# C tiles ahead of B tiles in the projection of a Mamba-2 mixer, and an earlier tanh of the first x tile

## The diff under test

The four C units come ahead of the four B units, in the weights and on every engine. The step sizes are computed two tiles later in program order (at the third to fifth tile), the cumulative sums stay ahead of the seventh tile, and their rows are kept and stored at the eighth. The B tiles take the PSUM banks that the C tiles had, and the other way round. After the tiles, ScalarE runs tanh of x tile 0 directly behind the exponentials, ahead of the fourth copy of B and of the z side; VectorE masks all four products of C and B behind the eviction of x tile 0 and gates that tile ahead of the fourth mask and of the z tile.

```diff
--- before.py
+++ after.py
@@ -95,7 +95,7 @@
 
 
 
-STAGES = (("gu0", 2 * NF, NK), ("down0", NK, NF), ("dt", 1, NK), ("b", GROUPS, NK), ("c", GROUPS, NK), ("xz", 2 * NX, NK),
+STAGES = (("gu0", 2 * NF, NK), ("down0", NK, NF), ("dt", 1, NK), ("c", GROUPS, NK), ("b", GROUPS, NK), ("xz", 2 * NX, NK),
           ("out", NK, NX), ("gu1", 2 * NF, NK), ("down1", NK, NF), ("kv", 4, NK))
 
 BLOCK = 512
@@ -128,10 +128,10 @@
                 banks.append(3 if i % 2 else 0)
             elif name == "dt":
                 banks.append(4)
-            elif name == "c":
+            elif name == "b":
                 banks.append((6, 7, 2, 1)[i])
             else:
-                banks.append(i % (4 if name == "b" else 6))
+                banks.append(i % (4 if name == "c" else 6))
             before.append(last.get(banks[-1], -1) + 1)
             last[banks[-1]] = len(banks) - 1
     tile["end"] = len(banks)
@@ -188,6 +188,9 @@
 
 
 GROUP_NORMS = tuple(4 * g + 4 for g in range(GROUPS - 1))
+
+
+B_C = [NX + (c + GROUPS) % (2 * GROUPS) for c in range(2 * GROUPS)]
 
 
 NORM = {"gu0": 0, "dt": 1, "gu1": 2, "kv": 3}
@@ -615,7 +618,7 @@
                 if g >= 2:
                     pe.wait_ge(cb_kept, g - 1)
                 else:
-                    pe.wait_ge(evicted, TILE["c"] + 1 + 2 * g)
+                    pe.wait_ge(evicted, TILE["b"] + 1 + 2 * g)
                 for i, c in enumerate(TILES):
                     done = pe.transpose(bank[6][:, i * P:(i + 1) * P], BT[:, g, c:c + P], ident)
                 done.then_inc(b_turned, 1)
@@ -686,14 +689,14 @@
                 dt_unit()
                 norm(NORM["dt"], 0)
                 for i in range(GROUPS):
-                    if i == 1:
+                    if i == 2:
                         turn_dt()
-                    split_unit(PLAN["b"] + i, TILE["b"] + i, 0, x_parts, ALL, True, True)
+                    split_unit(PLAN["c"] + i, TILE["c"] + i, 0, x_parts, C_COLS, True, True)
                 pe.wait_ge(rstd_ready, NORM["dt"] + 1)
                 for i in range(GROUPS):
                     if i == 2:
                         cumulate()
-                    split_unit(PLAN["c"] + i, TILE["c"] + i, 0, x_parts, C_COLS, True, True)
+                    split_unit(PLAN["b"] + i, TILE["b"] + i, 0, x_parts, ALL, True, True)
                 n, m = PLAN["xz"], TILE["xz"]
                 for part in range(2):
                     half_unit(n, m, part)
@@ -1073,7 +1076,7 @@
                     act.wait_ge(h_step, 7 * (p - 2) + 7)
                 if p == 0:
                     act.wait_ge(cum_kept, 2)
-                    act.wait_ge(evicted, TILE["c"] + 4)
+                    act.wait_ge(evicted, TILE["b"] + 4)
                 for h in range(2):
                     for v, (c0, c1) in enumerate(((0, CUT), (CUT, NL))):
                         done = act.activation(e[:, h, c0:c1], a[:, h, c0:c1], ACT.Relu, bias=acol[:, v, 2 * p + h:2 * p + h + 1], scale=-1.0)
@@ -1127,30 +1130,31 @@
                 split_hi(PLAN["dt"] + NSPLIT)
                 act.wait_ge(conv_prm, 1)
                 for c in range(2 * GROUPS):
-                    i0 = 0 if c < GROUPS else LATE
+                    i0 = LATE if c < GROUPS else 0
                     if c < 7:
-                        split_hi(PLAN["b"] + c + NSPLIT)
-                    if c == 6:
+                        split_hi(PLAN["c"] + c + NSPLIT)
+                    if c == 7:
                         keep_rows_of_sums()
-                    first_tap(c, NX + c, TILE["b"] + c, i0)
-                    if c >= 6:
-                        keep_b(c - 6)
+                    first_tap(c, B_C[c], TILE["c"] + c, i0)
                     if c == 0:
+                        act.preload_act_table_set("exp_and_others")
+                    if c == 2:
                         softplus(0)
-                    if c == 1:
+                    if c == 3:
                         act.preload_act_table_set("natural_log_exp_and_others")
                         softplus(1)
-                    if c < 2:
                         act.preload_act_table_set("exp_and_others")
                     conv_act(c, i0)
                 keep_cumulated()
                 n, m = PLAN["xz"], TILE["xz"]
+                keep_b(0)
+                keep_b(1)
+                first_tap(conv_of(0), 0, m)
                 keep_b(2)
-                first_tap(conv_of(0), 0, m)
                 exponentials(0)
+                conv_act(conv_of(0))
                 keep_b(3)
                 z_side(0)
-                conv_act(conv_of(0))
                 split_hi(n - 1 + NSPLIT)
                 z_act(0)
                 for g in range(GROUPS):
@@ -1591,30 +1595,29 @@
                 dve.wait_ge(mixer_loaded, 48)
 
                 def b_c_gate(c):
-                    conv_gate(c, BT[:, c, :] if c < GROUPS else CT[:, c - GROUPS, :], 0 if c < GROUPS else LATE)
+                    conv_gate(c, CT[:, c, :] if c < GROUPS else BT[:, c - GROUPS, :], LATE if c < GROUPS else 0)
                 for c in range(2 * GROUPS):
-                    dve.wait_ge(units_done, PLAN["b"] + c + 1)
-                    conv_in(c, NX + c, TILE["b"] + c, c >= GROUPS)
+                    dve.wait_ge(units_done, PLAN["c"] + c + 1)
+                    conv_in(c, B_C[c], TILE["c"] + c, c < GROUPS)
                     if c:
                         b_c_gate(c - 1)
-                    if c < 3:
-                        softplus(c)
-                    if c == 7:
-                        mask_cb(0)
-                    later_taps(c, NX + c, 0 if c < GROUPS else LATE)
+                    if c in (2, 3, 4):
+                        softplus(c - 2)
+                    later_taps(c, B_C[c], LATE if c < GROUPS else 0)
                     if c < 7:
-                        split_lo(PLAN["b"] + c + NSPLIT)
-                mask_cb(1)
+                        split_lo(PLAN["c"] + c + NSPLIT)
                 b_c_gate(2 * GROUPS - 1)
                 n, m = PLAN["xz"], TILE["xz"]
                 dve.wait_ge(units_done, n + 1)
                 conv_in(conv_of(0), 0, m)
+                mask_cb(0)
                 end_weights()
+                later_taps(conv_of(0), 0)
+                mask_cb(1)
                 mask_cb(2)
-                later_taps(conv_of(0), 0)
+                conv_gate(conv_of(0), xs[0])
                 mask_cb(3)
                 evict_z(0)
-                conv_gate(conv_of(0), xs[0])
                 z_gate(0)
                 weighted(0)
                 masked_decays(0, 0)
@@ -1897,8 +1900,8 @@
                     pool.memset(b[:, 0:3], 0.0).then_inc(cleared, 1)
                 pool.wait_ge(mixer_loaded, 48)
                 for c in range(2 * GROUPS):
-                    keep_rows(c, NX + c, TILE["b"] + c)
-                    if c == 6:
+                    keep_rows(c, B_C[c], TILE["c"] + c)
+                    if c == 7:
                         pool.wait_ge(cum_kept, 1)
                         pool.dma_start(cum_rows, arow[:]).then_inc(rows_stored, 16)
                 pool.wait_ge(rows_stored, 16)
@@ -2055,7 +2058,7 @@
     head_order = np.arange(QH).reshape(KVH // 2, 2, G).transpose(2, 0, 1).reshape(-1)
     weights = np.concatenate([
         gate_up_units(I["ffn1_w_gu"][0]), units(I["ffn1_w_down"][0]),
-        wdt, units(w_in[:, 2 * D_INNER:conv_end]),
+        wdt, np.roll(units(w_in[:, 2 * D_INNER:conv_end]), GROUPS, 0),
         in_turn(units(w_in[:, D_INNER:2 * D_INNER]), units(w_in[:, :D_INNER])),
         units(I["ssm_w_out"][0])[[NX // UNIT * i + a for i, a in OUT_ORDER]],
         gate_up_units(I["ffn2_w_gu"][0]), units(I["ffn2_w_down"][0]), units(I["w_kv"]),
```

## The program it belongs to

```python
proj = h @ w_in
z, xbc, dt_raw = proj[..., :D_INNER], proj[..., D_INNER:D_INNER + CONV_DIM], proj[..., D_INNER + CONV_DIM:]
xin = jnp.concatenate([conv0, xbc], axis=1)
xc = jax.nn.silu(conv_b + sum(xin[:, k:k + L] * conv_w[k] for k in range(CONV_WIDTH)))
# xc holds x (2048 features), then B (4 groups of 128), then C (4 groups of 128)
dt = jax.nn.softplus(dt_raw + dt_bias)
acs = jnp.cumsum(dt * a, axis=2)                     # inside chunks of 128
cb = jnp.einsum('bctgn,bcsgn->bcgts', cm, bm)
y_diag = jnp.einsum('bcgrts,bcsgrp->bctgrp', cb * decay, x * dt)
# plus the states of earlier chunks, the gate silu(z), a group norm and w_out
```

## The kernel as it stood

| | before |
|---|---|
| median of 3 runs | 1052.82 us (1051.76 to 1053.1) |
| profiled execution | 1052.24 us |
| its span (slowest core, 7) | 1050.5 us; all cores 1044.7 to 1050.5 |
| TensorE matmul busy | 1025.9 us (98%) |
| VectorE busy | 751.0 us (71%) |
| ScalarE busy | 605.1 us (58%) |
| chain that ended last | PE 88%, DVE 5%, DMA 3%, ACT 3%, issue 1% |
| granted clock, mean by core | 0.996 to 1.000 |

### One profiled run, no edit

How to read it: one execution, slowest core, us unless ns; L and a number is a source line. 1 busy time by engine, 2 the same in 40 slices (tenths; PEclk the granted TensorE clock), 3 DMA queues, 4 the chain that set the end, 5 groups by cost and what they waited for, 6 DMA issues and landing times.

```text
span 1050.5 us, 15389 instructions; the slowest of 8 cores (1044.7 to 1050.5 us)
## 1 busy us (share of the span) xinstructions
PE 1025.9 (98%) x5636; PEld 849.2 (81%) x5636; DVE 751.0 (71%) x1253; ACT 605.1 (58%) x1026; POOL 249.0 (24%) x256
## 2 busy tenths in 40 slices
PE   6999999999999999899999999999999999999997
PEld 4888888888888878788888889999999567666674
DVE  6545444444344359688999888988777899888996
ACT  4523333222222245768787856766656888788885
POOL 2000000000111220465665555222232910200000
PEclk9999999999999999899999999999999999999999
DMA  8432333332323253445444567997685999999990
GB/s 255 125 101 89 95 98 100 100 95 86 100 90 97 93 170 103 104 117 124 117 135 126 157 189 238 340 324 257 218 239 169 309 340 329 333 321 331 340 328 16
DMA packets 53123, 191.67 MB, mean 182 GB/s; under 512 B 6192, under 2 KB 6480, under 8 KB 52904
## 3 DMA queue, kind: packets, MB, share of 16 engines
q1 hardware_dynamic: 50424, 180.80, 54.3%
q0 software_dynamic: 2336, 9.32, 3.8%
q10 hardware_dynamic: 288, 0.56, 0.2%
HBM read 188.02 MB, written 3.13 MB: 182 GB/s over the span
## 4 chain that ended last, share of the span: by engine, by line
PE 88%; DVE 5%; DMA 3%; ACT 3%; issue 1%; POOL 0%; SPq 0%; ACTq 0%; DVEq 0%
PE psum L506 43%; PE psum L757 17%; PE psum L524 14%; PE psum L525 6%; DVE wlo L1374 2%; DMA wraw<-w 1%; PE psum L878 1%; DMA x<-x_in 1%; DVE cacc L1454 1%; ACT whi L959 1%; PE psum L633 1%; PE psum L648 1%; PE psum L645 1%; DMA A<-cum_rows 1%; PE psum L866 1%
## 5 line engine op out<-in xcount | busy, mean ns | idle before, releaser
L959 ACT ACTIVATE whi<-wraw 128x1024 fp32r<-128x1024 f32 (+1 forms) x345 | 357.3, 1045 | 301.3 <-PE psum L506 229.5
L1374 DVE TENSOR_TENSOR wlo<-wraw,whi 128x1024 fp32r<-128x1024 f32 (+1 forms) x310 | 379.0, 1237 | 100.3 <-ACT whi L959 97.8
L506 PE MATMUL psum<-xhl,whi 128*128 128x512 f32 (+1 forms) x1088 | 334.8, 391 | 9.7 <-DVE xhl L1379 9.6
L506 PEld LDWEIGHTS psum<-xhl,whi 128*128 128x128 f32 x1088 | 201.4, 190 | 52.2 <-issue 13.0
L506 PE MATMUL psum<-xhl,wlo 128*128 128x512 f32 (+1 forms) x544 | 210.0, 386 | 0.0
L506 PEld LDWEIGHTS psum<-xhl,wlo 128*128 128x128 f32 x544 | 103.2, 190 | 21.2
L524 PE MATMUL psum<-xhl_late,whi 128*128 128x400 f32 x352 | 104.0, 365 | 0.0
L1834 POOL TENSOR_TENSOR wlo<-wraw,whi 128x512 fp32r<-128x512 f32 x68 | 85.6, 1289 | 48.2 <-DVE yall L1569 29.7
L525 PE MATMUL psum<-xhl_late,wlo 128*128 128x200 f32 x352 | 89.7, 255 | 0.0
L757 PE MATMUL psum<-whi,xchi 128*72 128x512 f32 (+1 forms) x200 | 76.2, 381 | 1.0 <-DVE wlo L1374 0.5
L757 PE MATMUL psum<-wlo,xchi 128*72 128x512 f32 (+1 forms) x200 | 75.2, 376 | 0.0
(11 more groups left out here) (273 smaller groups left out, 1751.0 us busy)
## 6 DMA issues: line engine op xcount, KB each, us to landing
wraw<-w SPq DMA_DIRECT2D x328, 512.0 KB, 10.6
wraw<-w SPq DMA_DIRECT2D x16, 384.0 KB, 3.4
A<-cum_rows POOLq DMA_DIRECT2D x16, 200.0 KB, 5.7
x<-x_in SPq DMA_DIRECT2D x4, 512.0 KB, 10.5
hends<-ssm_state_t POOLq DMA_DIRECT2D x1, 2048.0 KB, 14.5
ssm<-hends POOLq DMA_DIRECT2D x4, 512.0 KB, 6.6
kv_kept<-cache_kv POOLq DMA_DIRECT2D x1, 480.0 KB, 6.5
cst<-consts ACTq DMA_DIRECT2D x1, 442.5 KB, 3.6
```

Source lines behind the costliest of these rows:

```text
L506: done = pe.matmul(tile_of(m, c0, c1), wt[s][:, k * P:(k + 1) * P], rhs[r](UNIT * a + k, c0, c1), start=first and k == 0 and i == 0, stop= ...
L959: act.activation(hi, raw, ACT.Copy).then_inc(weights_hi, 1)
L1374: dve.tensor_tensor(lo, raw, hi.bitcast(F32), ALU.subtract).then_inc(weights_lo, 1)
```

## Measured

The edit cost 0.77% of the run time.

The changed kernel takes 1061.01 us (median), against 1052.82 us before: a ratio of 1.0077, 95% interval 1.0063 to 1.0092. Runs in which one or both dies were held at a lower clock are left out of every ratio, and single times are quoted where a median would mix them in; the other three executions of the changed kernel took 1060.13, 1060.25 and 1061.01 us.

A forecast was written before the change was run, and what follows sets the result against it. It took VectorE, feeding a faster TensorE, to bound this stage: about 8 us of holes in place of 3.9, the 2.8 us clock loss moved but kept, so net 4 us slower: 1056.6 us, range 1052.0 to 1060.5.

The forecast's parts named there:

- TensorE gets to the sums before the step sizes: At the cumulative sums: TensorE would get there 5.5 us sooner, at 402 after a first wait, with step sizes near 408.
- a wait of 6 us for them: Ahead of the cumulative sums, TensorE would wait about 6 us for VectorE's step sizes, ready near 408 us.
- one of 2 us for a low half: At B's second unit, TensorE would wait 2 us: low half of the weights ready near 396.4, needed at 394.3.
- the clock loss of 2.8 us: TensorE's lower clock behind its wait ahead of turning x tile 0 cost about 2.8 us; predicted to stay, behind another wait.
- the new hole: TensorE's new idle time before the cumulative sums, about 8 us in all, was to carry the 2.8 us of lower clock.
- its old waste: Before the change: 3.9 us of TensorE idle ahead of turning x tile 0, about 2.8 us more by lower clock behind.
- the last hole: TensorE's 3.9 us wait ahead of turning x tile 0 should be gone, because TensorE arrives late.
- The earlier tanh: Tanh of x tile 0 no longer queues behind a copy of B and the z side, worth about 0.9 us.
- The rival: Early weights and timely step sizes would remove TensorE's waits and the clock loss: about 1047 us; chance of faster 0.13.
- both new waits: TensorE's predicted waits: 2 us for a B weight's low half, about 6 us for step sizes ahead of the cumulative sums.
- the old hole: TensorE's 3.9 us wait ahead of turning x tile 0 before the change, which the change tried to close.

## Afterwards

### Why the direction was right and the size wrong

The forecast was 1056.6 us (1052.0 to 1060.5); the measured time is 1061.01 us, just outside.

**The main cause.** With C first, VectorE and ScalarE have less work per unit just when the weights come late. The raw weights of the sixth unit after dt are held up by the 2 MB load of the states, which runs at the same time. A C tile costs VectorE 3.65 us where a B tile costs 5.2 us, so it has nothing left to do and sits idle for 3.1 to 5.0 us over the eight cores (4.75 us on the slowest), against 1.1 to 2.5 us before. Everything behind is late: a low half of B weights, the step sizes, the last B tile. With nothing changed but the states load (issued behind the fifth tile), the new order takes 1054.36 us, 6.65 of the 8.2 us back. The same move gives the old order nothing (1052.95 us, ratio 1.0001), since there the step sizes are ready 4.2 to 6.5 us before TensorE asks for them even with the late weights. So it is the order together with the late weights that costs. The remaining 1.5 us go with the wait for the step sizes, then 0.5 to 2.9 us, and the low clock behind it; with the cumulative sums also one tile later the time is 1052.4 to 1052.9 us in two runs, that of the kernel before.

**Right: TensorE gets to the sums before the step sizes.** The prediction put the step sizes near 408 us on core 7, 35.8 us behind the first matmul of the dt unit, with a wait of 6 us for them after one of 2 us for a low half. They came at 34.9 us on core 7 and 35.2 us on the slowest core, core 5. There the two waits were 3.1 and 2.5 us, 5.6 where 8 us was said (6.4 us with two small holes behind); over the eight cores they were 4.7 to 7.1 us together. The wait for the step sizes was smaller than said largely because TensorE came later, on core 5 at 32.1 us where 29.8 us was priced: its clock had already dropped behind the first hole (0.50 from 400.2 to 403.6 us), which the sum leaves out.

**Wrong: "the clock loss of 2.8 us moves to the new hole rather than vanishing".** This is the mis-sized term. On the slowest core there are two large holes now, each followed by a stretch at the lower clock, and together these stretches cost 5.1 us by the estimate of busy time times missing clock. Before, that same core lost none: its granted clock was 1.00 through the stage. The 2.8 us subtracted was that of another core, core 7 (and 8.4 x 0.34 is nearer 2.9).

**Wrong: one core taken for all.** This is the step that put the time too low. The prediction read the core that was slowest before, core 7, and subtracted its old waste, 3.9 us of hole and 2.8 us of clock. On that core the old waste was largest, so the net was smallest: 4 us by the forecast, 5.2 us as measured from the first matmul of the dt unit to the end (678.3 to 683.4 us). The time is that of the slowest core, and a core with little waste before had nearly the whole new loss to add: core 5 had 2.6 us of holes before and no loss by clock, and took 8.6 us more over the same stretch. The mean span grew by 6.9 us. The core that enters the stage last (375.0 us, against 372.2 us for core 7) should have been priced: 8 us of holes and 2.8 us of clock in place of its 2.6 us are 8.2 us more, a span of 1058.1 us against the 1058.4 us measured. That this comes so near is in part luck: the holes were priced too large (8 for 6.4 us) and the clock too small (2.8 for 5.1 us), and the two errors nearly cancel.

**Right: the last hole goes.** The wait ahead of the turning of x tile 0 fell from 3.9 us (core 7) to 0.3 us. It brought nothing, as TensorE arrived late.

**The earlier tanh** of x tile 0 was priced at 0.9 us. Alone in the old kernel it measured 1052.61 us, ratio 0.9998. The fourth mask had moved behind the gate, and the turning waited for that mask instead, 1.6 to 3.3 us.

**The rival did not come about.** It said that with early weights and step sizes in time both new waits shrink to nothing, for about 1047 us. The weights landed at 395.5 us on the slowest core. Even with the states load and the sums both moved, when both waits are gone and the old hole is down to 0.3 us, the time was 1052.4 to 1052.9 us and not 1047: a wait of 0.5 to 2.5 us stood at the product of C and B instead.

### What to carry to other kernels

Before short pieces of work are put first, look at what arrives late at that point: here the long pieces hid a late transfer and the short ones exposed it, and an engine that follows its program order then carries the delay to all that stands behind. A wait that is taken away alone may open again at the next meeting of the same two engines, as it did here both with the cumulative sums one tile later and with the step sizes made early (2.5 to 3 us back of 8.2). Forecast the slowest core of the new kernel, not the new time of the core that was slowest: add the new waste to every core, with its own holes and clock taken off.

### What the runs showed of the hardware

Short holes bring TensorE's clock down, but not each time. Before, a hole of 1.9 us on core 3 was followed by a mean granted clock of 0.83 over 10 us; on core 5 holes of 2.6 us in all, the longest 2.3 us, left it at 1.00. After, the hole of 2.5 us on core 5 was followed by 0.50 from 400.2 to 403.6 us. The levels are 1.2 and 2.4 GHz: when the changed kernel was run with its cumulative sums one tile later, the stretch from 428 to 431 us, behind a hole of 4.6 us, had a granted clock of 0.50. What decides whether a hole of 2 us brings it down was not tried. The Trainium skill, page "TensorE: Matmul & The Clock Gate", section "What's actually happening", gives the same two levels; the trace agrees.

A 2 MB load on another queue delayed weights that were asked for at about the same time: on core 7 before, the raw unit landed 14.2 us after its slot came free (378.2 to 392.35 us), against a median of 4.0 us for the units asked for from 370 to 420 us. With the old order this delay cost nothing that could be measured (1052.95 us with the load moved, 1052.82 us without), which the profile's waits of ScalarE (7.9 us for DMA between 360 and 480 us) would not have told by themselves.
